# A three-tap convolution as 32-channel column tiles on three shifted copies, in an eight-core decoder trunk

### What is the reference?

```python
def reference(x, ...):
    ...
    pos = jnp.arange(S)
    split_idx = [int(c) for c in np.cumsum(IN_SIZES)[:-1]]
    for l in range(DEPTH):
        h = rmsnorm(x, norm_mix_pre[l])
        proj = h @ w_in[l].astype(dt)
        (q, k, v, g_ret, sc_b, sc_c, sc_x, cf_a, cf_b, gate_logits) = jnp.split(proj, split_idx, axis=-1)

        qh = rotary(q.astype(jnp.float32).reshape(B, S, RET_HEADS, RET_QK_DIM), pos)
        kh = rotary(k.astype(jnp.float32).reshape(B, S, RET_HEADS, RET_QK_DIM), pos) * (RET_QK_DIM ** -0.5)
        vh = v.astype(jnp.float32).reshape(B, S, RET_HEADS, RET_V_DIM)
        o = head_groupnorm(retention_chunkwise(qh, kh, vh)).reshape(B, S, MIX_WIDTH).astype(dt)
        y_ret = (jax.nn.silu(g_ret) * o) @ w_ret_out[l].astype(dt)

        u = causal_dwconv(sc_c * sc_x, sc_conv_w[l])
        y_sc = (sc_b * u) @ w_sc_out[l].astype(dt)

        glu = cf_a * jax.nn.sigmoid(cf_b)
        c = causal_dwconv(glu, cf_conv_w[l], cf_conv_b[l])
        c = jax.nn.silu(layernorm(c, cf_ln_g[l], cf_ln_b[l]))
        y_cf = c @ w_cf_out[l].astype(dt)

        gates = jax.nn.sigmoid(gate_logits).reshape(B, S, N_BRANCH, D)
        merged = gates[:, :, 0] * y_ret + gates[:, :, 1] * y_sc + gates[:, :, 2] * y_cf
        x = x + rmsnorm(merged @ w_o[l].astype(dt), norm_mix_post[l])

        h = rmsnorm(x, norm_ffn_pre[l])
        up = causal_dwconv(h @ w_up[l].astype(dt), ffn_conv_w[l])
        gate, val = jnp.split(up, 2, axis=-1)
        f = (jax.nn.silu(gate) * val) @ w_down[l].astype(dt)
        x = x + rmsnorm(f, norm_ffn_post[l])
    return x
```

### What does the change do?

The 3-tap convolution reads three copies of the padded tile, each shifted by one position, which DMAs lay on three groups of 32 partitions; SyncE issues six of a block's twelve copies and GpSimd the other six. A matmul then takes 96 rows against 32 columns, and four of them, one for each 32 channels, cover a block. The convolution of a block comes two blocks after its projections, and that of the last one inside the merge, whose order of branches becomes retention, Conformer, short convolution. What the words "all that" stand for is in the diff too: the rotary cosines of the second half move from GpSimd to VectorE, the rotary and decay work is spread otherwise over the chunks, the rotary exchange of the second half is issued earlier, and the last Conformer convolution precedes the last retention transposes.

```diff
@@ -263,8 +266,9 @@
     VB, SG = [place(52 + i, [512], BF16) for i in range(2)], [place(54 + i, [512], BF16) for i in range(2)]
     KZ, SMK = [place(56 + i, [256], BF16) for i in range(2)], [place(58 + i, [512], BF16) for i in range(2)]
     ON, AA = [place(60 + 2 * i, [512], F32) for i in range(2)], [place(64 + i, [512], BF16) for i in range(2)]
-    PJ, BJ = [place(66 + 3 * i, [1026], BF16) for i in range(2)], [place(72 + 2 * i, [1024], BF16) for i in range(2)]
-    DGS = [place(76 + i, [3, 128], BF16) for i in range(2)]
+    PJ, BJ = [place(66 + 3 * i, [1026], BF16) for i in range(2)], [place(kb, [1024], BF16) for kb in (72, 74, 52)]
+
+    SS, WS = [place(78, [4, 1024], BF16), place(56, [4, 1024], BF16)], [place(76 + 0.25 * i, [4, 32], BF16) for i in range(2)]
     G, CB = place(78, [4, 1056], BF16), [place(kb, [1024], BF16) for kb in (20, 22, 28, 30)]
     CSQ = [place(kb, [1024], BF16) for kb in (36, 38, 32, 34)]
...
@@ -500,8 +505,8 @@
                 for name in ("v", "g"):
                     ret_mm.note(("block", block_no[(s, name)]))
                 cf_conv(s, 2)
+                cf_conv(s, 3)
                 ret_tail(s, 7)
-                cf_conv(s, 3)
                 banks.size = 8
 
             def sc_front(s, j):
...
@@ -523,19 +528,21 @@
                     key = (s, j, pt, "u")
                     b, free = banks.take(("sc",) + key, sc_dve, key)
                     pe.wait_ge(*free)
-                    pe.wait_ge(sc_dve, (s, j, 1, 2))
-                    for t3 in range(3):
-                        t = pe.e.matmul(PS[:, b, :], lhsT=DGS[j % 2][:, t3, :], rhs=PJ[j % 2][:, pt * 512 + t3:pt * 512 + t3 + 512],
-                                        start=t3 == 0, stop=t3 == 2)
+                    pe.wait_ge(sc_dve, (s, j, "ws"))
+                    pe.wait_ge(ss_in[j % 2], (s, j))
+                    pe.wait_ge(sp_in[j % 2], (s, j))
+                    for c in range(4):
+                        t = pe.e.matmul(PS[c * 32:(c + 1) * 32, b, :], lhsT=WS[j % 2][0:96, c, :],
+                                        rhs=SS[j % 2][0:96, c, pt * 512:(pt + 1) * 512], start=True, stop=True)
                     t.then_inc(sc_mm.h, sc_mm.inc(key))
 
             def sc(s):
-                sc_front(s, 0)
+
                 for j in range(4):
-                    if j < 3:
-                        sc_front(s, j + 1)
-                    sc_tail(s, j)
-                sc_mm.note(("end", s))
+                    sc_front(s, j)
+                    if j >= 2:
+                        sc_tail(s, j - 2)
+                sc_tail(s, 2)
 
             def cf_front(s, j, pt):
                 W = ring(s, "cf%d" % j)
...
@@ -589,7 +596,7 @@
                     block_ready(s, "gb%d" % f)
                     for pt in range(2):
                         sl = slice(pt * 512, (pt + 1) * 512)
-                        for br in range(3):
+                        for br in BR:
                             key = (s, f, pt, br)
                             b, free = banks.take(("mg",) + key, mrg_act, key)
                             pe.wait_ge(*free)
@@ -597,6 +604,8 @@
                                 t = pe.e.matmul(PS[:, b, :], lhsT=Wg[:, kc, br * 128:(br + 1) * 128], rhs=HT[:, kc, sl],
                                                 start=kc == 0, stop=kc == 7)
                             t.then_inc(mrg_mm.h, mrg_mm.inc(key + ("g",)))
+                            if (f, pt, br) == (0, 0, 1):
+                                sc_tail(s, 3)
                             b, free = banks.take(("my",) + key, mrg_dve, key)
                             pe.wait_ge(*free)
                             if br == 0:
...
@@ -798,8 +807,8 @@
                 for pt in range(2):
                     key = (s, j, pt)
                     act.wait_ge(sc_mm, key + (0,))
-                    act.wait_ge(sc_dve, (s, j - 2, pt, "u"))
-                    act.e.activation(out=BJ[j % 2][:, pt * 512:(pt + 1) * 512], in_=bank(("sc",) + key + (0,)), func=AF.Copy
+                    act.wait_ge(sc_dve, (s, j - 3, pt, "u"))
+                    act.e.activation(out=BJ[j % 3][:, pt * 512:(pt + 1) * 512], in_=bank(("sc",) + key + (0,)), func=AF.Copy
                                      ).then_inc(sc_act.h, sc_act.inc(key + (0,)))
                     act.wait_ge(sc_mm, key + (1,))
                     act.wait_ge(sc_dve, (s, j - 1, pt, 2))
...
@@ -960,22 +968,23 @@
 
             def sine(s, which, pt):
                 key = (s, which, pt)
-                w, dst = (0, KT) if which == "k" else (1, QT)
-                cols = slice(pt * 512, (pt + 1) * 512)
+                w = 0 if which == "k" else 1
                 dve.wait_ge(rope_in[pt], s)
                 dve.wait_ge(px_in[w], (s, pt))
                 dve.e.tensor_tensor(out=PX[w], in0=PX[w], in1=ROPE[pt][:, 1, :].unsqueeze(1).to_broadcast([128, 2, 512]), op=ALU.mult
                                     ).then_inc(qk_dve.h, qk_dve.inc(key + (1,)))
+
+            def rotated(s, which, pt):
+                key = (s, which, pt)
+                w, dst = (0, KT) if which == "k" else (1, QT)
+                cols = slice(pt * 512, (pt + 1) * 512)
                 dve.wait_ge(qk_dve, key + (1,))
-                if pt == 1:
-                    dve.wait_ge(qk_pool, key)
                 dve.e.tensor_tensor(out=dst[:, :, cols], in0=PR[w], in1=PX[w], op=ALU.add
                                     ).then_inc(qk_dve.h, qk_dve.inc((s, "rope", which, pt)))
 
             def decay(s, pt):
 
                 cols = slice(pt * 512, (pt + 1) * 512)
-                dve.wait_ge(cst_in, "cst")
                 dve.wait_ge(qk_dve, (s, "rope", "q", pt))
                 xi = CST[:, C_XI:C_XI + 256].rearrange("p (c n) -> p c n", n=128)
...
@@ -1053,14 +1063,17 @@
                 l, hf = s % 2, s // 2
                 P = PJ[j % 2]
                 dve.wait_ge(sc_mm, (s, j - 2, 1, "u"))
+                if j >= 2:
+                    dve.wait_ge(ss_in[j % 2], (s, j - 2))
+                    dve.wait_ge(sp_in[j % 2], (s, j - 2))
                 if hf == 0:
                     dve.e.memset(P[:, 0:2], 0.0).then_inc(sc_dve.h, sc_dve.inc((s, j, "h")))
                 else:
                     dve.wait_ge(sc_dve, (s - 2, j, "ph"))
                     dve.e.tensor_copy(out=P[:, 0:2], in_=PH[:, l, j, :]).then_inc(sc_dve.h, sc_dve.inc((s, j, "h")))
-                for t3 in range(3):
-                    c = PV_SCW + j * 3 + t3
-                    dve.e.tensor_scalar(out=DGS[j % 2][:, t3, :], in0=ident_f, scalar1=PV[:, l, c:c + 1], scalar2=None, op0=ALU.mult)
+                w = PV[0:96, l, PV_SCW + j * 4:PV_SCW + (j + 1) * 4]
+                dve.e.tensor_tensor(out=WS[j % 2][0:96], in0=CST[0:96, C_D1:C_D1 + 32].unsqueeze(1).to_broadcast([96, 4, 32]),
+                                    in1=w.unsqueeze(2).to_broadcast([96, 4, 32]), op=ALU.mult).then_inc(sc_dve.h, sc_dve.inc((s, j, "ws")))
                 for pt in range(2):
                     key = (s, j, pt)
                     dve.wait_ge(sc_mm, key + (2,))
...
@@ -1123,18 +1136,20 @@
                 for f in range(8):
                     for pt in range(2):
                         m = MM_[pt]
-                        for br in range(3):
+                        for br in BR:
                             key = (s, f, pt, br)
+                            if key == (s, 0, 0, 1):
+                                sc_tail(s, 3)
                             dve.wait_ge(mrg_mm, key + ("y",))
                             dve.wait_ge(mrg_act, key)
-                            out = m if br == 0 else TM[br - 1]
+                            out = m if br == 0 else TM[br % 2]
                             dve.e.scalar_tensor_tensor(out=out, in0=SGM[br], scalar=1.0, in1=bank(("my",) + key), op0=ALU.add, op1=ALU.mult
                                                 ).then_inc(mrg_dve.h, mrg_dve.inc(key))
                             dve.wait_ge(mrg_dve, key)
-                            if br == 1:
+                            if br == 2:
                                 dve.e.tensor_tensor(out=m, in0=m, in1=TM[0], op=ALU.add).then_inc(mrg_dve.h, mrg_dve.inc(key + ("m",)))
-                            elif br == 2:
-                                dve.wait_ge(mrg_dve, (s, f, pt, 1, "m"))
+                            elif br == 1:
+                                dve.wait_ge(mrg_dve, (s, f, pt, 2, "m"))
                                 dve.e.tensor_tensor(out=MT[:, f, pt * 512:(pt + 1) * 512], in0=m, in1=TM[1], op=ALU.add
                                                     ).then_inc(mrg_dve.h, mrg_dve.inc(key + ("mt",)))
 
...
@@ -1191,16 +1206,19 @@
                     cf_front(s, 0, 0)
                 cosine(s, "k", 0)
                 sine(s, "k", 0)
+                rotated(s, "k", 0)
                 if s > 0:
                     cf_front(s, 0, 0)
                 cosine(s, "q", 0)
                 sine(s, "q", 0)
-                decay(s, 0)
```

(79 more changed lines are left out.)

### Where does the old version spend its time?

The page is one execution under the profiler, slowest core; times in us unless marked ns, Lnnn a source line. Parts: engine busy times, 40 slices in busy tenths (PEclk is TensorE's granted clock), DMA queues, the critical chain, the costliest instruction groups (busy, mean ns, idle before and its releaser), DMA issues.

```text
span 2257.6 us, 32525 instructions; the slowest of 8 cores (2243.2 to 2257.6 us)
## 1 busy us (share of the span) xinstructions
PE 2153.3 (95%) x11352; PEld 1000.5 (44%) x11352; DVE 1288.7 (57%) x1868; ACT 857.2 (38%) x1305; POOL 567.6 (25%) x657
## 2 busy tenths in 40 slices
PE   4899999999989999999988999999999899999998
PEld 2344444444444444444444444444444444444443
DVE  2754447774473546776348344677735734468752
ACT  3353226442335224544234422444323442254431
POOL 1111005442121102444212110344422110044420
PEclk9999999999999999999999999999999999999999
DMA  8544345861145433875344534287504354329511
GB/s 200 118 87 75 71 78 95 147 114 29 51 105 95 74 71 57 141 130 103 112 111 100 106 63 81 39 155 126 103 1 96 76 98 84 72 50 164 103 28 57
DMA packets 56720, 206.92 MB, mean 92 GB/s; under 512 B 9584, under 2 KB 9712, under 8 KB 50416
## 3 DMA queue, kind: packets, MB, share of 16 engines
q0 software_dynamic: 31680, 148.91, 37.7%
q1 hardware_dynamic: 24880, 55.92, 8.6%
HBM read 319.68 MB, written 8.39 MB: 145 GB/s over the span
## 4 chain that ended last, share of the span: by engine, by line
PE 84%; DVE 6%; issue 3%; DMA 3%; ACT 2%; SPq 1%; POOL 1%; DVEq 0%; ACTq 0%; POOLq 0%
PE PS L646 25%; PE PS L597 14%; PE PS L695 13%; PE PS L516 7%; PE PS L609 7%; PE PS L625 4%; PE PS L551 3%; PE PS L566 2%; PE PS L409 2%; PE PS L415 2%; DMA X<-x 1%; PE PS L394 1%; DMA arena<-arena 1%; SPq L1409 1%; PE PS L380 1%
## 5 line engine op out<-in xcount | busy, mean ns | idle before, releaser
L646 PE MATMUL PS<-HT,RING 128*128 128x512 bf16 x2816 | 614.4, 380 | 11.7 <-ACT HT L748 5.1
L646 PEld LDWEIGHTS PS<-HT,RING 128*128 128x128 bf16 x2816 | 275.4, 98 | 344.1 <-issue 18.7
L597 PE MATMUL PS<-HT,RING 128*128 128x512 bf16 x1536 | 362.9, 379 | 0.0
L864 ACT ACTIVATE arena<-PS,PVt 128x1024 f32<-128x1024 f32 x176 | 195.6, 1113 | 301.6 <-PE PS L646 301.6
L695 PE MATMUL PS<-arena 128*128 128x512 bf16 x1408 | 307.0, 379 | 0.4 <-POOL arena L1349 0.4
L1167 DVE SCALAR_TENSOR_TENSOR arena<-PS,PVt,arena 128x1023 f32<-128x1023 f32 x176 | 225.7, 1282 | 122.2 <-ACT FH L866 72.6
L1349 POOL TENSOR_TENSOR arena<-arena 128x1024 bf16<-128x1024 f32 x88 | 207.0, 2353 | 349.5 <-DVE arena L1170 172.3
L1131 DVE SCALAR_TENSOR_TENSOR arena<-arena,PS 128x512 f32<-128x512 f32 x192 | 132.1, 688 | 254.7 <-PE PS L609 237.7
L854 ACT ACTIVATE arena<-PS 128x512 f32<-128x512 f32 x192 | 113.7, 596 | 357.1 <-PE PS L597 349.1
L1265 POOL DMA_DIRECT2D RING<-wst x176 | 100.9, 577 | 548.0 <-PE PS L609 463.4
L1170 DVE SCALAR_TENSOR_TENSOR arena<-PS,PVt,arena 128x1022 f32<-128x1022 f32 x176 | 225.6, 1282 | 18.4
(11 more groups left out here) (102 smaller groups left out, 2106.1 us busy)
## 6 DMA issues: line engine op xcount, KB each, us to landing
RING<-wst POOLq DMA_DIRECT2D x112, 512.0 KB, 7.2
RING<-wst POOLq DMA_DIRECT2D x32, 1152.0 KB, 9.7
arena<-wst POOLq DMA_DIRECT2D x44, 512.0 KB, 9.0
arena<-arena SPq DMA_DIRECT2D x256, 65.8 KB, 2.0
RING<-wst POOLq DMA_DIRECT2D x16, 1024.0 KB, 8.9
RING<-wst POOLq DMA_DIRECT2D x16, 768.0 KB, 15.4
X<-x SPq DMA_DIRECT2D x16, 512.0 KB, 5.1
arena<-arena SPq DMA_DIRECT2D x64, 128.0 KB, 3.7
```

The source lines that it names most:

```text
L597: t = pe.e.matmul(PS[:, b, :], lhsT=Wg[:, kc, br * 128:(br + 1) * 128], rhs=HT[:, kc, sl], start=kc == 0, stop=kc == 7)
L646: u = pe.e.matmul(PS[:, at[gv] + pt, :], lhsT=W[:, kc, gv * 128:(gv + 1) * 128], rhs=HT[:, kc, pt * 512:(pt + 1) * 512], start=kc == 0, st ...
L864: a = act.e.activation(out=ACC[j % 2][gv], in_=pair(("up",) + key), func=AF.Copy, scale=PV[:, l, c:c + 1])
```

### What were the times without the change?

| what | value |
|---|---|
| time, median of 3 runs | 2258.32 us (2256.56 to 2258.4) |
| profiled execution: time, span of the slowest core | 2259.12 us, 2257.6 us |
| spans of the 8 cores | 2243.2 to 2257.6 us |
| granted TensorE clock of the cores | 0.989 to 0.994 |
| TensorE busy | 2153.3 us (95%) |
| VectorE, ScalarE, GpSimd busy | 1288.7, 857.2, 567.6 us |
| chain of waits, share of TensorE | 84% |

### What happened to the run time?

Run time went up by 1.2%.

The changed kernel took 2289.57 us, median of 4 runs, against 2258.36 us for the kernel before: ratio 1.012, 95% interval 1.0068 to 1.0173, that is some 27 us slower (15 to 39 us). Of the four runs one (2586.72 us, with a granted clock of 0.85 to 0.86 on one die) is left out of the ratio, and the profiled one (2298.82 us) has two cores at a granted clock of 0.81 for most of some 160 us of the first pass, while the other two took 2278.70 and 2280.32 us, 20 and 22 us more than before (ratio 1.009). What follows is read from the second pass of the slowest core (2297.1 us), or as a mean over the eight cores.

The account below looks back on a forecast made before the run. TensorE was taken to bound the kernel (84% of the chain of waits); 2258 us less 26 us in the retention part plus 18 us in the merge, convolution saving included, gave 2250 us, range 2224 to 2276.

Parts of the forecast that it names:

- loss of 18 us in the merge: Merge: waits for the later Conformer branch and last block's product, convolution saving included, lose 4.5 us in each of four stages.
- gain of 26 us in the retention part: Retention part: cosines off GpSimd, last convolution filling idle time, earlier rotary exchange; 5.5 to 6.5 us a stage, 26 us.
- The convolution's saving: Short convolution: eight column-tiled matmuls take 0.45 us a block against some 1.3 us; 0.85 us a block, 13.6 us over 16.
- The wait in the merge: Merge: Conformer branch ready 12 us after the last projection, asked for second at about 5 us; TensorE stands near 7 us.
- The loss a pass: Merge stage: near 7 us of waiting, then over 1 us for the last block's product, with the convolution's saving in: 4.5 us.
- VectorE's load: Retention part: VectorE, now carrying the cosines, gives back half the gain, leaving 13 us; with dearer merge waits 2269 us; slower 0.30.
- 24 us of merge waits: Merge, in the strongest opposing case: waits cost 6 us a stage, 24 us, beside a halved retention gain, 2269 us; slower 0.30.

### Why was the prediction wrong?

The forecast was a gain of 8 us (2250 us, 2224 to 2276 us), as the difference of a loss of 18 us in the merge and a gain of 26 us in the retention part. The kernel became slower: by 27 us by the ratio (15 to 39 us), by 20 and 22 us in its runs of 2278.70 and 2280.32 us. Both mechanisms are there, and both terms were mis-sized, in the same direction: the gain came to 11 us and not 26, the loss to 31 us and not 18.

**The main cause.** The merge takes the Conformer branch second, while the layer norm that feeds it has become later, so TensorE waits 6.3 us for it in each of four passes and then computes at half clock for some 4 us. With the changed kernel's order, its copies and its later convolution kept but the layer-norm product on GpSimd left out, that wait falls to 1.2 us and the kernel takes 0.9997 of the time before, instead of 1.012 (1.009 in the two runs just named): this one wait with what follows it is worth 22 to 28 us, 26 us by the traces. With only the order of branches put back (the Conformer branch third) the kernel takes 1.0012 of the time before, though the branch is ready no sooner: 18 to 24 us, 20 us by the traces, go with the order. The two figures are not to be added, as both runs cut the same wait.

**The convolution's saving: right.** It was put at 0.85 us a block, and two blocks went from 2.76 us to 1.05 us. It is 13.6 us in all, and the merge loses more than twice that. The page TensorEngine Tiling (Array Packing) of the Trainium skill, section Theoretical Speedup, gives up to 4 times where a dimension is 32 or less. The trace agrees for the 32-column matmuls of the Conformer convolution, of which 64 end in 3.64 us, 57 ns apiece, against 230 ns for each of the twelve full ones; the sixteen of the new convolution end in 1.05 us, 66 ns apiece.

**The wait in the merge: right in kind and in size.** The forecast had the branch ready 12 us after the last projection and asked for at 5 us. It is ready at 12.5 us, asked for at 6.4 us, and the wait is 6.31 us. Two steps on the way were off against each other, so that the 12 us came out partly by luck: GpSimd's copies start 2.95 us after the last projection and not at 2 us, and the six issues take 2.98 us and not the 3.5 us that were priced by a weight load (0.59 us an issue). Before, the branch was ready at 9.70 us and asked for at 9.9 us:

```profile
758.62 1.02 PE L609 MATMUL PS<-arena,RING 128*128 128x512 bf16 x4
```

Of the 6.3 us, 3.5 us come from asking earlier (2.6 us for the branch in front of it that moved behind it, the rest for the shorter convolution and a wait of 0.3 us that is gone) and 2.8 us from readiness that moved from 9.70 to 12.54 us. Half of that second part is GpSimd's six copy issues: with all copies issued by SyncE instead, the branch is ready at 11.10 us. The other 1.4 us goes with VectorE, which now starts the last block's product only after a convolution that TensorE does behind the last projection (it waits 6.93 us for it and finishes at 772.77 us, 2.3 us after that projection, against 0.9 us before); this is read from the trace, and no run took that wait away.

**What followed the wait: left out.** The loss a pass was put at 4.5 us (a wait of 7 us and 1 us for the last block's product, less 3.4 us saved); from the first projection to the output projection it is 179.50 - 171.40 = 8.1 us, 32 us in four passes, or 7.7 us and 31 us without the first passes of two cores whose granted clock was 0.81 there. The missing step is the clock, a term that the forecast put at nothing. TensorE ran at full clock (granted 1.00, the 2.4 GHz level) up to the wait; from 783.1 to 787.3 us, right behind it, the granted clock is 0.50 (the 1.2 GHz level), and the groups there take 1.86 us instead of 1.03 and 3.30 us instead of 1.89: 2.2 us a pass. Where the wait was cut to 1.2 us, the same groups took 1.02 and 1.89 us. The page TensorE: Matmul & The Clock Gate of the Trainium skill, Part 1, tells of two states, 1.2 GHz when cold and 2.4 GHz when busy. The trace agrees: matmuls start 0.43 us apart behind the wait and 0.22 us apart ahead of it. A further 0.90 us at the head of the merge, where its first gate waits for VectorE's late product to free a PSUM bank, was left out as well. Added up, 6.3 us of wait, 2.2 us at the lower clock, 1.3 us for the last block's product and 0.9 us for the bank, less 3.4 us saved, make 7.3 of the 7.7 us.

**The gain in the retention part: too large by 15 us.** It was put at 26 us by adding up idle times that the change removes. With everything but the short convolution and the merge's order applied, the kernel is 10.9 us faster (7 to 14.5 us). The idle times did go: on the slowest core 18.6 us before the retention products became 3.4 us, and 8.6 us before the last transposes became none. But TensorE came sooner to its next waits: 14.4 us for rotated tiles that VectorE now finishes in the chunk just ahead of their use, where there had been 8.3 us, 3.3 us more in front of the layer norm, and two waits of 8.3 and 4.8 us at the start. As a mean over the cores the waits before the retention products and the last transposes became 19 us shorter together, but all of TensorE's idle time only 5 us. The forecast named VectorE's load as a risk, and priced the half that would then be left at 13 us; with its 24 us of merge waits beside that (2269 us in all) it lies nearer to both measured terms than the forecast does.

**The sum.** By the traces the merge costs 31 us, and the rest of the change, run alone, brings 11 us by its measured time: 20 us slower, as in the two runs that took 20 and 22 us more than before; the 27 us of the ratio lie above it by the third run (2298.82 us), in which two cores had a granted clock of 0.81 in the first pass. The forecast's chain from 2258 us was 26 us down and 18 us up; it should have been 11 down and 31 up.

What stays open: the new waits of 8.3 and 4.8 us at the start and the late start of VectorE's product were not tried by themselves, and the gain of 11 us has no full account in the traces, whose mean spans differ by 4.4 us. And even with the Conformer branch early the new convolution does not pay: in the kernel without the layer-norm product the stage takes 172.98 us against 171.40 us. What is left of the Conformer wait (1.22 us), the last block's product (1.34 us) and the bank wait (0.90 us) use up the 3.4 us saved, and in one of the four passes the last block's copies come too late as well.

### What carries over to other kernels?

When a kernel that hardly idles reorders its consumers, write down for each one when it will ask and when its producer will be ready, on one time axis; an operand that was ready at the moment it was asked for has no slack, and where its consumer moves up, the wait grows by as much: here 3.5 us, 2.6 us of it by the order alone. Price a wait on TensorE with its aftermath: here 6.3 us of idling cost 2.2 us more at the lower clock. And do not add up idle times as gains: an engine that comes through one wait sooner meets the next, so here two waits became 19 us shorter as a mean over the cores, TensorE's whole idle time only 5 us, and the kernel 11 us faster.

### What was not expected?

Moving GpSimd's six copy issues to SyncE, which cleared 2.98 us from the engine that holds up the branch, moved the branch by 1.44 us only and the end of the first three branches by 0.5 us, because SyncE's copies of the last two blocks then landed too late: their convolutions wait 1.4 us a pass for them, where they had not waited at all. The delay came back through another queue.
